# Router transposes taken from the unscaled rows, and the logits of a tile moved directly behind the next tile's products

## The chip, the cores and the metric

The kernel runs on one core of a Trainium2 chip. The metric is device time in microseconds (us) of one execution. Engines are called PE (TensorE matmul), PEld (its weight loads), DVE (VectorE), ACT (ScalarE), POOL (GpSimd) and SP (SyncE, which here only starts transfers). All data are fp32.

## What is computed

One layer of a recurrent decoder trunk, for a prompt of 512 tokens and 8 single-token samples (520 rows of 1024). After the mixer, the part that the change touches is this, per row:

```python
x = x + mix                                   # mix = concat(group A, group B) @ w_out
xn = x * rsqrt(mean(x * x) + EPS) * ln2_g     # RMSNorm
p_group = softmax(xn @ wg + bg)               # 4 groups
logits  = xn @ we + be                        # 4 x 8 experts
# top-1 group, top-2 experts in it, their weights, then the experts' gated MLPs
y = sum over the 2 experts of weight * ((silu(xn @ w1) * (xn @ w3)) @ w2)
x = x + y
```

The norm's factor `rsqrt(mean(x*x)+EPS)`, called RSTD below, is one number per row. It can therefore be applied to the row before the router's product, or to the row's 36 logits after it.

## The kernel before

Each engine has its own program, written by hand, and they meet only at semaphores. An engine runs its instructions strictly in the order written, so an instruction that waits holds up all that stand behind it. The part around the change is the last third of the mixer, and works on five tiles of rows in the order `TILE_ORDER = [0, 4, 1, 2, 3]`: tile 0 has 128 prompt rows, the second one has the 8 sample rows (the small tile), and then come three more of 128. The index `i` counts in this order, so `i = 1` is the small tile.

For each tile:

- PE makes the output product in two halves of 512 columns (`out_rows(i, 0)` and `out_rows(i, 1)`, L1551; L1399 for the small tile), each of 8 matmuls, which the profile records as 16.
- DVE adds each half from PSUM to the rows X (`residual`, L1245, and L1249 for the small tile, where a half takes four additions, since its product lies in four strips). Each half raises `s_opr`.
- ACT squares and sums the row (L793), takes the root (L795), DVE inverts it (`invert_root`, L892), and ACT writes the scaled row to XS (L797), which SP stores to DRAM for the experts' gathers.
- PE transposes the rows (`x2t`, L1374, 8 transposes into two PSUM banks), DVE copies them to XNT with the gain ln2_g (`evac_xt`, L887, two instructions).
- PE multiplies by the router's weights (`lg`, L1590, 8 matmuls, 36 columns), DVE adds the bias (L1262) and works out the tile's choice of experts (`route`, L1212 to L1237, small dependent steps).

When all five tiles are routed, PE counts the rows of each expert (`pos`, L1606), and DVE and POOL build tables from it, gather rows and begin the expert stage. That stage goes through 16 pairs of experts (L1629 and L1653), whose weights are streamed from DRAM into four slots. A slot is loaded again only once PE has used it.

`rotation()` gives every short-lived PSUM result one of three banks in order of use. `claim` waits until the former result of a bank has been read, `written` and `await_ps` hand a result over, and `read` and `await_read` give it back.

Of the kernel before, what the change touches and what calls it, by code (L numbers as in the profile page):

```python
# [21 lines left out]
ALU = mybir.AluOpType  # L22
# [3 lines left out]
P = 128  # L26
# [4 lines left out]
KD = D // P  # L31
# [30 lines left out]
def rotation():  # L62

    r = []
    for i in range(NT):
        r += [("xt", i, 0), ("xt", i, 1)]
    for name in ("xr", "fx"):
        for m in range(NH):
            r += [(name, m, 0), (name, m, 1)]
            if (name, m) == ("xr", 0):  # L70
                r += [("par", 0), ("par", 1)]
    for m in range(NH):
        r += [("q", m, 0), ("q", m, 1)]
        r += [(g, m, h) for g in ("gx", "ga") for h in range(2)]
    r += [("v", c) for c in TILE_ORDER]
    r += [("xtail",)]
    for s in range(8):
        r += [("gr" if s < 4 else "g", s % 4, 0), ("gr" if s < 4 else "g", s % 4, 1)]
        if s % 2 and s >= 3:
            r += [("mean", (s - 3) // 2)]  # L80
        if s == 6:
            r += [("ost", 0)]
    r += [("mean", 3), ("ost", 1), ("mean", 4), ("htail",)]
    for i in range(NT + 2):
        if i > 1:
            r += [("lg", i - 2)]
        if 1 <= i <= NT:
            r += [("x2t", i - 1, 0), ("x2t", i - 1, 1)]
    r += [("pos",)]
    return {name: (n % NR, n // NR) for n, name in enumerate(r)}  # L90

# [4 lines left out]
def build(nc, x_prompt, x_sample, state_hgrn, state_rglru, state_conv, lower_bounds, ln1_g, w_in,  # L96
# [14 lines left out]
    with ExitStack() as ctx:  # L111
# [538 lines left out]
        def _(act):  # L650
# [133 lines left out]
            for i, c in enumerate(TILE_ORDER):  # L784
                n = ROWS[c]
                act.wait_ge(s_opr, 2 * i + 2)
                if i == 0:
                    act.wait_ge(s_sout[0], 16 * 4)
                    act.wait_ge(s_sout[1], 16 * 4)
                if i >= 2:  # L790
                    act.wait_ge(s_xst, NT + i - 1)
                    act.wait_ge(s_xn[i % 2], 16 * (i // 2))
                act.activation(XS[0:n, i % 2, :], X[0:n, c, :], ACT.Square, accum_out=SSQ[0:n, c:c + 1]).then_inc(s_ssq, 1)  # L793
                act.wait_ge(s_ssq, NT + i + 1)
                act.activation(RSTD[0:n, c:c + 1], SSQ[0:n, c:c + 1], ACT.Sqrt, scale=1.0 / D, bias=EPSC[0:n, :]).then_inc(s_root, 1)  # L795
                act.wait_ge(s_rstd, NT + i + 1)
                act.activation(XS[0:n, i % 2, :], X[0:n, c, :], ACT.Copy, scale=RSTD[0:n, c:c + 1]).then_inc(s_xs, 1)  # L797
# [68 lines left out]
        def _(dve):  # L866
# [386 lines left out]


            dve.wait_ge(s_gain[1], 16)
            for i in range(NT + 2):
                if i < NT:
                    residual(i, 0)
                if i > 1:
                    ps = await_ps(dve, ("lg", i - 2))  # L1260
                    n = ROWS[TILE_ORDER[i - 2]]
                    read(dve.tensor_tensor(LG[0:n, i - 2, :], ps[0:n, 0:GROUPS + NE], RB[0:n, :], ALU.add), ("lg", i - 2))  # L1262
                if i < NT:
                    residual(i, 1)
                if 1 <= i <= NT:
                    evac_xt("x2t", i - 1, G2, TILE_ORDER[i - 1])
                if i < NT:
                    invert_root(NT + i, TILE_ORDER[i])
                if i > 1:
                    await_read(dve, ("lg", i - 2))  # L1270
                    route(i - 2, TILE_ORDER[i - 2])
            dve.sem_inc(s_oh, 1)


# [89 lines left out]
        def _(pe):  # L1364
            pe.wait_ge(s_const, 1)

            def transpose_rows(name, i, c):

                n = ROWS[c]
                xv = XS[0:n, i % 2, :].rearrange("t (p k) -> t k p", k=KD)  # L1370
                for j in range(2):
                    ps = claim(pe, (name, i, j))
                    for k in range(4):
# [2 lines left out]

            for i in range(NT):
                pe.wait_ge(s_xs, i + 1)
                transpose_rows("xt", i, i)
                bank, use = ROT[("xt", i, 1)]  # L1380
                pe.wait_ge(s_written[bank], use + 1)
                pe.sem_inc(s_xst, 1)
# [195 lines left out]
            pe.wait_ge(s_y, NH + 1)  # L1578
            out_rows(0, 0, part=1)
            out_rows(0, 1, part=1)  # L1580
            for i in range(NT + 2):
                if 0 < i < NT:
                    out_rows(i, 0)
                if i > 1:
                    c = TILE_ORDER[i - 2]
                    n = ROWS[c]
                    ps = claim(pe, ("lg", i - 2))
                    await_read(pe, ("x2t", i - 2, 1))
                    for k in range(KD):
                        ins = pe.matmul(ps[0:n, 0:GROUPS + NE], XNT[:, k, c * P:c * P + n], WR[:, k, :],  # L1590
                                        start=(k == 0), stop=(k == KD - 1))
                    written(ins, ("lg", i - 2))
                if 0 < i < NT:
                    out_rows(i, 1)
                if 1 <= i <= NT:
                    pe.wait_ge(s_xs, NT + i)
                    transpose_rows("x2t", i - 1, TILE_ORDER[i - 1])
                    bank, use = ROT[("x2t", i - 1, 1)]
                    pe.wait_ge(s_written[bank], use + 1)
                    pe.sem_inc(s_xst, 1)  # L1600


            ps = claim(pe, ("pos",))
# [122 lines left out]
```

## Time and profile before

| | us |
|---|---|
| median of 3 runs | 661.94 |
| lowest and highest | 661.4, 662.04 |
| span of the profiled execution, first to last instruction | 656.5 |
| PE busy | 510.5 (78%) |
| DVE busy | 230.2 (35%) |
| ACT busy | 142.6 (22%) |
| POOL busy | 79.2 (12%) |

The profile shows one execution, and all times in the sections below are on its own clock, from its first instruction. Its own time is its span, 656.5 us. The runs' median is 5.4 us longer, because it also holds what lies before the first and after the last instruction. A difference worked out inside the span is carried over to the median as it is.

### The profile page before, as it was taken

The numbers are of one execution on the slowest core, as the hardware profiler recorded it, in microseconds if no ns is written. First come the engines' busy times: TensorE is split into PE (matmuls) and PEld (weight loads), VectorE is DVE, ScalarE is ACT, GpSimd is POOL, SyncE is SP. The second block draws the span as 40 slices with busy tenths as digits, with TensorE's granted clock in tenths as the row PEclk, the third lists the DMA queues.
The fourth block names the chain that finished last, engine by engine and source line by source line (L and its number), as shares of the span: only waits on it lengthen the run. The fifth ranks groups of instructions, "written<-read, shape, count | busy, mean of one in ns | idle before, by whom it ended". The sixth has DMA issues, their size and how long they took to land. (4 is left out here: it accounts for less than half of the span.)

```text
span 656.5 us, 6560 instructions
## 1 busy us (share of the span) xinstructions
PE 510.5 (78%) x2320; PEld 296.6 (45%) x2320; DVE 230.2 (35%) x519; ACT 142.6 (22%) x267; POOL 79.2 (12%) x129
## 2 busy tenths in 40 slices
PE   3999999999999989999459839395684929478800
PEld 3788888358888733545333313132231313123200
DVE  3353112694987565233721111111020111101158
ACT  7211044704256352212100000000010000001123
POOL 4000000100211211000030111102011111101014
PEclk9899999999999979999559869788795969779955
DMA  9403110412341439210969999999999999969263
GB/s 300 151 0 129 57 72 12 152 53 77 100 165 64 144 122 308 116 44 22 342 230 331 375 376 337 388 336 394 336 369 376 355 379 331 398 198 381 82 280 130
DMA packets 90494, 144.62 MB, mean 220 GB/s; under 512 B 6489, under 2 KB 72197, under 8 KB 85856
## 3 DMA queue, kind: packets, MB, share of 16 engines
q1 hardware_dynamic: 79608, 100.57, 45.9%
q10 hardware_dynamic: 3888, 28.31, 10.6%
q0 software_dynamic: 6976, 15.44, 7.1%
q8 instruction: 14, 0.23, 0.2%
q14 instruction: 8, 0.07, 0.0%
HBM read 137.49 MB, written 15.10 MB: 232 GB/s over the span
## 5 line engine op out<-in xcount | busy, mean ns | idle before, releaser
L1390 PE MATMUL ps<-XNT,WC 128*128 128x260 f32 x640 | 144.8, 386 | 1.2 <-PE ps L1390 0.6
L1390 PEld LDWEIGHTS ps<-XNT,WC 128*128 128x128 f32 x640 | 121.9, 192 | 23.3 <-issue 4.0
L1629 PE MATMUL ps<-WC,XRC 128*64 128x512 f32 x128 | 69.0, 700 | 66.7 <-DMA GY<-in_exp_w 66.7
L1294 DVE TENSOR_TENSOR XRC<-ps,XRC 128x256 f32<-128x256 f32 x16 | 6.8, 424 | 184.2 <-ACT XRC L810 184.2
L1629 PE MATMUL ps<-GY,XRC 128*64 128x512 f32 x128 | 69.0, 701 | 0.0
L1629 PEld LDWEIGHTS ps<-WC,XRC 128*64 128x64 f32 x128 | 19.8, 162 | 107.7 <-issue 107.6
L1629 PE MATMUL ps<-SLOT,XRC 128*64 128x512 f32 x240 | 59.0, 617 | 2.4 <-DMA SLOT<-in_exp_w 2.4
L1551 PE MATMUL ps<-WC,GY 128*128 128x512 f32 x128 | 58.6, 611 | 1.0 <-DVE GY L1184 0.6
L810 ACT ACTIVATE XRC<-ps 128x256 f32<-128x256 f32 x16 | 6.1, 383 | 209.2 <-PE ps L1629 209.2
L609 POOL DMA_INDIRECT expert_rows<-T,SIDX x16 | 16.1, 1008 | 236.9 <-ACT T L824 220.1
L1551 PEld LDWEIGHTS ps<-WC,GY 128*128 128x128 f32 x128 | 24.4, 196 | 29.4 <-issue 28.2
L1629 PEld LDWEIGHTS ps<-SLOT,XRC 128*64 128x64 f32 x240 | 18.1, 142 | 37.4 <-issue 34.1
L1617 PE MATMUL ps<-IDENT,T 128*128 128x128 f32 x128 | 19.3, 299 | 14.0 <-DMA T<-xn_rows,GIDX 12.7
L1289 DVE TENSOR_TENSOR XRC<-ps,G 128x512 f32<-128x512 f32 x32 | 20.6, 685 | 25.8 <-PE ps L1617 25.8
L1653 PE MATMUL ps<-WC,XRC 128*64 128x512 f32 x128 | 28.9, 593 | 0.6 <-ACT XRC L814 0.6
L1653 PE MATMUL ps<-SLOT,XRC 128*64 128x512 f32 x120 | 28.9, 592 | 0.0
L1439 PE MATMUL ps<-WC,XNT 128*128 128x512 f32 x64 | 28.2, 596 | 0.3 <-DVE Vt L1022 0.3
L1299 DVE COPY T<-ps 128x512 f32<-128x512 f32 x16 | 11.1, 691 | 44.3 <-PE ps L1653 44.3
L1617 PEld LDWEIGHTS ps<-IDENT,T 128*128 128x128 f32 x128 | 16.8, 197 | 15.6 <-issue 13.7
L824 ACT ACTIVATE T<-ps 128x512 f32<-128x512 f32 x16 | 9.6, 597 | 64.7 <-issue 50.3
L1374 PE MATMUL ps<-IDENT,XS 128*128 128x128 f32 (+1 forms) x80 | 13.6, 320 | 10.4 <-ACT XS L669 10.3
L1629 PEld LDWEIGHTS ps<-GY,XRC 128*64 128x64 f32 x128 | 19.9, 163 | 0.0
(273 smaller groups left out, 587.7 us busy)
## 6 DMA issues: line engine op xcount, KB each, us to landing
SLOT<-in_exp_w SPq DMA_DIRECT2D x32, 1024.0 KB, 12.4
WC<-in_exp_w SPq DMA_DIRECT2D x18, 1024.0 KB, 13.3
GY<-in_exp_w SPq DMA_DIRECT2D x16, 1024.0 KB, 17.7
WC<-in_exp_w ACTq DMA_DIRECT2D x14, 1024.0 KB, 8.5
SLOT<-in_exp_w ACTq DMA_DIRECT2D x13, 1024.0 KB, 8.8
WC<-in_w_in SPq DMA_DIRECT2D x6, 2048.0 KB, 9.2
WC<-in_w_out SPq DMA_DIRECT2D x2, 2048.0 KB, 7.8
X<-in_x_prompt SPq DMA_DIRECT2D x4, 512.0 KB, 4.7
```

What stands on the lines that cost most here:

```text
L609: pool.indirect_dma_start(out=ye_dram, out_offset=bass.IndirectOffsetOnAxis(ap=SIDX[:, p, :].bitcast(U32), axis=0), in_=YO[p], in_offset=None,
L824: act.activation(YO[p][:, 0:512], PS[5][:, :], ACT.Copy).then_inc(s_ya, 1)
L1289: dve.tensor_tensor(XGT[p][:, 4 * j:4 * j + 4, :], PS[j][:, :].rearrange("p (k t) -> p k t", k=4), bc(G2[:, 4 * j:4 * j + 4], 2, P), ALU.m ...
L1294: dve.tensor_tensor(HG[p], PS[2 + p][:, FE:2 * FE], HS[p], ALU.mult).then_inc(s_hg, 1)
L1299: dve.tensor_copy(YO[p][:, 512:1024], PS[6][:, :]).then_inc(s_yd, 1)
L1374: ins = pe.transpose(ps[:, k * P:k * P + n], xv[:, 4 * j + k, :], IDENT[0:n, 0:n])
L1390: ins = pe.matmul(ps[:, 0:HALF], WC[:, j % 2, k, m * P:(m + 1) * P], XNT[:, k, hf * HALF:(hf + 1) * HALF], start=(k == 0), stop=(k == KD - 1))
L1439: ins = pe.matmul(ps[:, :], XNT[:, k, c * P:(c + 1) * P], WC[:, 1, k, :], start=(k == 0), stop=(k == KD - 1))
L1551: ins = pe.matmul(ps[:, :], rows, weights, start=(j == 0), stop=(j == 2 * NH - 1), skip_group_check=True)
L1617: ins = pe.transpose(PS[k // 4][:, (k % 4) * P:(k % 4 + 1) * P], xv[:, k, :], IDENT[:])
L1629: ins = pe.matmul(PS[2 + p][at:at + CAP, :], XGT[p][:, k, at:at + CAP], weights[two][0][:, k, :], start=(k == 0), stop=(k == KD - 1), tile ...
L1653: ins = pe.matmul(PS[5 + half][at:at + CAP, :], HT[p][:, j, at:at + CAP], weights[two][1][:, j, half * 512:(half + 1) * 512], start=(j == ...
```

## The change

Three things are done together.

1. PE transposes X itself and not the scaled copy XS. It waits for the two halves' additions (`s_opr`) instead of `s_xs`. ACT still writes XS, for the gathers, but no longer waits until PE has transposed XS (`s_xst`).
2. The factor RSTD goes on the logits: the bias addition becomes a `scalar_tensor_tensor`, logits times RSTD plus bias.
3. The order in PE's and DVE's programs: the transposes of tile `i-1` stand between the two product halves of tile `i` (before: behind the second), and its logits directly behind the second half of tile `i` (before: between the halves of tile `i+1`). DVE copies the transposes between its two additions of tile `i`, and routes tile `i-1` behind them (before: one tile later).

```diff
@@ rotation()
-    for i in range(NT + 2):
-        if i > 1:
-            r += [("lg", i - 2)]
-        if 1 <= i <= NT:
-            r += [("x2t", i - 1, 0), ("x2t", i - 1, 1)]
+    for i in range(NT):
+        r += [("x2t", i, 0), ("x2t", i, 1), ("lg", i)]
@@ ACT
                 if i >= 2:
-                    act.wait_ge(s_xst, NT + i - 1)
                     act.wait_ge(s_xn[i % 2], 16 * (i // 2))
@@ DVE
-            for i in range(NT + 2):
+            residual(0, 0)
+            residual(0, 1)
+            invert_root(NT, TILE_ORDER[0])
+            for i in range(1, NT + 1):
+                c = TILE_ORDER[i - 1]
+                n = ROWS[c]
                 if i < NT:
                     residual(i, 0)
-                if i > 1:
-                    ps = await_ps(dve, ("lg", i - 2))
-                    n = ROWS[TILE_ORDER[i - 2]]
-                    read(dve.tensor_tensor(LG[0:n, i - 2, :], ps[0:n, 0:GROUPS + NE], RB[0:n, :], ALU.add), ("lg", i - 2))
+                evac_xt("x2t", i - 1, G2, c)
                 if i < NT:
                     residual(i, 1)
-                if 1 <= i <= NT:
-                    evac_xt("x2t", i - 1, G2, TILE_ORDER[i - 1])
+                ps = await_ps(dve, ("lg", i - 1))
+                dve.wait_ge(s_rstd, NT + i)
+                read(dve.scalar_tensor_tensor(out=LG[0:n, i - 1, :], in0=ps[0:n, 0:GROUPS + NE], scalar=RSTD[0:n, c:c + 1],
+                                              in1=RB[0:n, :], op0=ALU.mult, op1=ALU.add), ("lg", i - 1))
                 if i < NT:
                     invert_root(NT + i, TILE_ORDER[i])
-                if i > 1:
-                    await_read(dve, ("lg", i - 2))
-                    route(i - 2, TILE_ORDER[i - 2])
+                await_read(dve, ("lg", i - 1))
+                route(i - 1, c)
@@ PE
-            for i in range(NT + 2):
-                if 0 < i < NT:
+            for i in range(1, NT + 1):
+                c = TILE_ORDER[i - 1]
+                n = ROWS[c]
+                if i < NT:
                     out_rows(i, 0)
-                if i > 1:
-                    c = TILE_ORDER[i - 2]
-                    n = ROWS[c]
-                    ps = claim(pe, ("lg", i - 2))
-                    await_read(pe, ("x2t", i - 2, 1))
-                    for k in range(KD):
-                        ins = pe.matmul(ps[0:n, 0:GROUPS + NE], XNT[:, k, c * P:c * P + n], WR[:, k, :],
-                                        start=(k == 0), stop=(k == KD - 1))
-                    written(ins, ("lg", i - 2))
-                if 0 < i < NT:
+                pe.wait_ge(s_opr, 2 * i)
+                transpose_rows("x2t", i - 1, c, X[0:n, c, :])
+                if i < NT:
                     out_rows(i, 1)
-                if 1 <= i <= NT:
-                    pe.wait_ge(s_xs, NT + i)
-                    transpose_rows("x2t", i - 1, TILE_ORDER[i - 1])
-                    bank, use = ROT[("x2t", i - 1, 1)]
-                    pe.wait_ge(s_written[bank], use + 1)
-                    pe.sem_inc(s_xst, 1)
+                ps = claim(pe, ("lg", i - 1))
+                await_read(pe, ("x2t", i - 1, 1))
+                for k in range(KD):
+                    ins = pe.matmul(ps[0:n, 0:GROUPS + NE], XNT[:, k, c * P:c * P + n], WR[:, k, :],
+                                    start=(k == 0), stop=(k == KD - 1))
+                written(ins, ("lg", i - 1))
```

The lines behind the change move up by one to four places; where both kernels are named, the line is that of the kernel meant. The order of instructions is shown at four places. First PE, from the small tile's products to those of the tile behind it. Before (ps6 and ps7 are the two halves of the small tile's product, ps1 and ps2 hold the transposes of tile 0, ps0 its logits):

```order
L1399 MATMUL ps6<-WC,GY 8x512 x8
L1399 MATMUL ps7<-WC,GY 8x512 x8
L1374 MATMUL ps1<-IDENT,XS 128x128 x4
L1374 MATMUL ps2<-IDENT,XS 128x128 x4
L1551 MATMUL ps4<-WC,GY 128x512 x8
L1590 MATMUL ps0<-WR,XNT 128x36 x8
L1551 MATMUL ps5<-WC,GY 128x512 x8
```

After:

```order
L1398 MATMUL ps6<-WC,GY 8x512 x8
L1373 MATMUL ps1<-IDENT,X 128x128 x4
L1373 MATMUL ps2<-IDENT,X 128x128 x4
L1398 MATMUL ps7<-WC,GY 8x512 x8
L1592 MATMUL ps0<-WR,XNT 128x36 x8
L1550 MATMUL ps4<-WC,GY 128x512 x8
L1373 MATMUL ps1<-IDENT,X 128x8 x4
```

The logits of tile 0 stood behind a half of a 128-row product, and now stand ahead of it, behind half of the small tile's product.

Second, PE at the end of the products. Before (ps4 and ps5 are the halves of the last tile's product):

```order
L1551 MATMUL ps4<-WC,GY 128x512 x8
L1590 MATMUL ps0<-WR,XNT 128x36 x8
L1551 MATMUL ps5<-WC,GY 128x512 x8
L1374 MATMUL ps1<-IDENT,XS 128x128 x4
L1374 MATMUL ps2<-IDENT,XS 128x128 x4
L1590 MATMUL ps0<-WR,XNT 128x36 x8
L1374 MATMUL ps1<-IDENT,XS 128x128 x4
L1374 MATMUL ps2<-IDENT,XS 128x128 x4
L1590 MATMUL ps0<-WR,XNT 128x36 x8
```

After:

```order
L1592 MATMUL ps0<-WR,XNT 128x36 x8
L1550 MATMUL ps4<-WC,GY 128x512 x8
L1373 MATMUL ps1<-IDENT,X 128x128 x4
L1373 MATMUL ps2<-IDENT,X 128x128 x4
L1550 MATMUL ps5<-WC,GY 128x512 x8
L1592 MATMUL ps0<-WR,XNT 128x36 x8
L1373 MATMUL ps1<-IDENT,X 128x128 x4
L1373 MATMUL ps2<-IDENT,X 128x128 x4
L1592 MATMUL ps0<-WR,XNT 128x36 x8
```

The transposes of the last tile but one (`i = 3`) stood behind the last product half, and now stand ahead of it.

Third, DVE at the small tile. Before, from the first addition of the small tile:

```order
L1249 TENSOR_TENSOR X<-ps6,X 8x512 x4
L1249 TENSOR_TENSOR X<-ps7,X 8x512 x4
L887 TENSOR_TENSOR XNT<-ps1,G2 128x4x128
L887 TENSOR_TENSOR XNT<-ps2,G2 128x4x128
L892 RECIPROCAL RSTD<-RSTD 8x1
```

After:

```order
L1245 TENSOR_TENSOR X<-ps6,X 8x512 x4
L883 TENSOR_TENSOR XNT<-ps1,G2 128x4x128
L883 TENSOR_TENSOR XNT<-ps2,G2 128x4x128
L1245 TENSOR_TENSOR X<-ps7,X 8x512 x4
L1265 SCALAR_TENSOR_TENSOR Vt<-ps0,RSTD,RB 128x36
```

The copies of tile 0's transposes moved ahead of the second half's four additions; the first half's four still stand ahead of them.

Fourth, DVE at the end, between the last steps of one tile's `route` and the first of the next (Vt holds the logits and the tables). Before:

```order
L1233 TENSOR_TENSOR Vt<-Vt 128x32
L1237 TENSOR_TENSOR Vt<-Vt 128x32
L1262 TENSOR_TENSOR Vt<-ps0,RB 128x36
L887 TENSOR_TENSOR XNT<-ps1,G2 128x4x128
L887 TENSOR_TENSOR XNT<-ps2,G2 128x4x128
L1212 COPY Vt<-Vt 128x4
```

After:

```order
L1229 TENSOR_TENSOR Vt<-Vt 128x32
L1233 TENSOR_TENSOR Vt<-Vt 128x32
L883 TENSOR_TENSOR XNT<-ps1,G2 128x4x128
L883 TENSOR_TENSOR XNT<-ps2,G2 128x4x128
L1265 SCALAR_TENSOR_TENSOR Vt<-ps0,RSTD,RB 128x36
L1208 COPY Vt<-Vt 128x4
```

In both, the copies of the last tile's transposes stand behind a whole `route`: before that of `i = 2`, now that of `i = 3`.

## Rows read from the trace of the kernel before

**Rows 1.** The page: busy time and share by engine, and granted TensorE clock in tenths.

```profile
PE 510.5 (78%) x2320; PEld 296.6 (45%) x2320; DVE 230.2 (35%) x519; ACT 142.6 (22%) x267; POOL 79.2 (12%) x129
...
PEclk9899999999999979999559869788795969779955
```

**Rows 2.** Timeline of PE, 253 to 292 us (start, duration, engine, line, tiles).

```profile
253.66 3.62 PE L1399 MATMUL ps<-WC,GY 128*8 128x512 f32 x32
257.40 1.16 PE L1374 MATMUL ps<-IDENT,XS 128*128 128x128 f32 x8
258.71 7.10 PE L1551 MATMUL ps<-WC,GY 128*128 128x512 f32 x16
265.65 1.87 PE L1590 MATMUL ps<-WR,XNT 128*128 128x36 f32 x16
267.36 7.11 PE L1551 MATMUL ps<-WC,GY 128*128 128x512 f32 x16
...
290.21 1.05 PE L1374 MATMUL ps<-IDENT,XS 128*128 128x128 f32 x8
291.42 7.11 PE L1551 MATMUL ps<-WC,GY 128*128 128x512 f32 x16
```

**Rows 3.** Timeline of DVE at the small tile; in brackets its idle time before.

```profile
253.77 0.69 DVE L1245 TENSOR_TENSOR X<-ps,X 128x512 f32<-128x512 f32 x1 [2.64 <-PE ps L1551]
256.00 0.17 DVE L892 RECIPROCAL RSTD<-RSTD 128x1 f32<-128x1 f32 x1 [1.54 <-ACT RSTD L795]
256.08 5.70 DVE L1249 TENSOR_TENSOR X<-ps,X 8x512 f32<-8x512 f32 x8
261.81 1.29 DVE L887 TENSOR_TENSOR XNT<-ps,G 128x512 f32<-128x512 f32 x2
```

**Rows 4.** Timeline of PE from the last products to the count of rows.

```profile
309.24 1.95 PE L1590 MATMUL ps<-WR,XNT 128*128 128x36 f32 x16 [1.18 <-DVE XNT L887]
311.02 1.38 PE L1374 MATMUL ps<-IDENT,XS 128*128 128x128 f32 x8
314.57 3.60 PE L1590 MATMUL ps<-WR,XNT 128*128 128x36 f32 x16 [2.17 <-DVE XNT L887]
322.20 0.98 PE L1606 MATMUL ps<-Vt,LTRI 128*128 128x192 f32 x2 [4.04 <-DVEq L1272]
```

**Rows 5.** Timeline of DVE in the same stretch.

```profile
307.21 0.69 DVE L1245 TENSOR_TENSOR X<-ps,X 128x512 f32<-128x512 f32 x1 [6.75 <-PE ps L1551]
...
309.44 0.16 DVE L892 RECIPROCAL RSTD<-RSTD 128x1 f32<-128x1 f32 x1 [0.35 <-ACT RSTD L795]
...
313.03 0.20 DVE L1262 TENSOR_TENSOR Vt<-ps,RB 128x36 f32<-128x36 f32 x1
313.14 1.28 DVE L887 TENSOR_TENSOR XNT<-ps,G 128x512 f32<-128x512 f32 x2
```

**Rows 6.** Timeline of ACT: the last scaled tile.

```profile
309.64 1.15 ACT L797 ACTIVATE XS<-X,RSTD 128x1024 f32<-128x1024 f32 x1 [0.23 <-DVE RSTD L892]
```

**Rows 7.** Timeline of PE: two of its waits elsewhere, and products at the lower clock.

```profile
235.39 1.05 PE L1504 MATMUL ps<-XS,QS 128*32 128x512 f32 x4 [1.96 <-DVE XS L1108]
...
240.34 5.23 PE L1551 MATMUL ps<-WC,GY 128*128 128x512 f32 x8
...
365.61 8.78 PE L1629 MATMUL ps<-SLOT,XRC 128*64 128x512 f32 x32 [2.39 <-DMA SLOT<-in_exp_w]
```

**Rows 8.** Windows: busy us (instructions) of PE, PEld, DVE, ACT, POOL; granted clock, DMA share, GB/s.

```profile
236.70:243.40 6.70, 5.84 (x12) 2.78 (x11) 3.95 (x10) 3.70 (x7) 0.34 (x1) 0.50 0.16 49
...
311.80:341.00 29.20, 12.07 (x80) 10.34 (x78) 14.18 (x69) 1.89 (x4) 3.76 (x6) 0.50 0.83 275
...
366.40:369.70 3.30, 3.30 (x10) 0.98 (x8) 0.00 (x0) 0.00 (x0) 1.25 (x2) 0.50 1.04 405
```

**Rows 9.** The page's groups: PE in the expert stage (busy, mean ns, idle before).

```profile
L1629 PE MATMUL ps<-WC,XRC 128*64 128x512 f32 x128 | 69.0, 700 | 66.7 <-DMA GY<-in_exp_w 66.7
```

**Rows 10.** Timeline of SP's queue: the first weights for a used slot.

```profile
349.48 2.89 SPq L439 DMA_DIRECT2D SLOT<-in_exp_w  x3
```

More of the change, by code:

```diff
@@ L1365, in _, with transpose_rows @@
             pe.wait_ge(s_const, 1)
-            def transpose_rows(name, i, c):
+            def transpose_rows(name, i, c, rows):
                 n = ROWS[c]
-                xv = XS[0:n, i % 2, :].rearrange("t (p k) -> t k p", k=KD)
+                xv = rows.rearrange("t (p k) -> t k p", k=KD)
                 for j in range(2):
@@ L1378, in _ @@
                 pe.wait_ge(s_xs, i + 1)
-                transpose_rows("xt", i, i)
+                transpose_rows("xt", i, i, XS[0:ROWS[i], i % 2, :])
                 bank, use = ROT[("xt", i, 1)]
```

## The prediction

> **What bounds the kernel now.** I began with the page: PE is busy for 510.5 of 656.5 us, and no other engine is over half [rows 1]. The clock row shows that PE does not always run at full clock: the tenths fall to 5 in the two slices from 311 to 344 us among others, just where the products of the mixer end [rows 1]. A share over the whole span says little here, so I read the timelines of PE, DVE and ACT side by side for the stretch that the diff touches, 253 to 323 us. It falls in two. From 253.66 us to about 307 us PE sets the pace: its pieces follow each other without a gap (7.10 us for a product half, 1.87 us for a tile's logits, 1.16 us for its transposes), with one pause of 0.12 us, from 253.66 + 3.62 = 257.28 to 257.40 [rows 2]. Whatever is added to PE there moves everything behind it. From 307.21 us, when DVE begins the last addition, to 322.20 us, when PE begins to count the experts' rows, a chain through DVE sets the pace and PE waits for it: 1.18, 2.17 and 4.04 us [rows 4, 5].
>
> Behind 322.20 us comes the expert stage. PE waits in it 66.7 us for weights [rows 9], so transfers bound it; but these transfers start from PE: the first load for a used slot is issued at 349.48 us [rows 10], behind PE's first expert pass, which needs the gathered rows and so the count at 322.20. I therefore take a shift of the count to pass on in full to the end.
>
> **The change, part by part, up to the last product.** From 253.66 us to the end of the last product half, both kernels have the same product halves and the logits of the first three tiles in the order. Two things differ.
>
> *One more tile of transposes.* Those of i = 3 stood behind the last half, where PE has idle time, and now stand ahead of it, where PE has none. From one such block to the product behind it takes 291.42 - 290.21 = 1.21 us [rows 2]. That is +1.21 us. They read X and not XS; the shape is the same, so I take the same price.
>
> *A new wait at the small tile.* The logits of tile 0 need its transposes copied to XNT by DVE. Before, a product half of 6.94 us (258.71 to 265.65) lay between transposes and logits, and the copies (261.81 + 1.29 = 263.10) were done long before PE came to the logits [rows 2, 3]. Now only half of the small tile's product lies there, 3.62 / 2 = 1.81 us [rows 2]. PE: first half of the small tile until 253.66 + 1.81 = 255.47, transposes 1.21 (tile 0's additions ended at 253.77 + 0.69 = 254.46 [rows 3], so the new wait on them costs nothing), second half 1.81, free at 258.49. DVE: it is held until 256.00 by ACT's root, then has the four additions of the small tile's first half, which stand ahead of the copies. The eight together, to the next instruction, take 261.81 - 256.08 = 5.73 us, so four take 2.87 and end at 258.95; the copies take 1.29 [rows 3] and end at 260.24. From the end of the copies to the first logits there are 314.57 - 313.14 - 1.28 = 0.15 us [rows 4, 5]. So PE starts the logits at 260.39 and has waited 1.90 us. Queued behind are all its remaining product halves. Bounds: the wait is no shorter than 1.6 us even if changing between the small tile's matmuls and transposes costs PE 0.3 us (the waits fill with that, and the sum stays), and each of the DVE terms is a measured duration of the same instruction.
>
> Removed: the pause of 0.12 us, as the transposes no longer wait for XS. Sum up to the last product: 1.21 + 1.90 - 0.12 = **+2.99 us**.
>
> At the other tiles no wait arises. The copies of a tile's transposes have a product half of 6.94 us beside them, and DVE's work for a tile (additions, copies, routing of about 3.6 us) is far below the 16 us that PE needs for one. ACT's scaled rows are now only for the gathers, which start behind the count.
>
> **From the last product to the count.** Let R be the start of DVE's last addition. Before, R = 307.21 and the count begins at R + 14.99 [rows 4, 5]. After: the root is inverted at R + 2.23 (309.44 - 307.21). Then DVE routes i = 3: as before for i = 2, 313.03 - 309.44 = 3.59 us, to R + 5.82. Its logits are there by then: PE starts them directly behind the product and needs 1.95 us. The last tile's transposes, which before had to wait for ACT's scaled rows (309.64 + 1.15 = 310.79 [rows 6]) and began at 311.02 [rows 4], can now begin behind these logits at about R + 1.8. But nobody waits for them sooner: the copies stand behind the route on DVE, in both kernels. Copies 1.28 + 0.15 us to R + 7.25, logits 3.60 us, as they ran at half clock before (granted clock 0.50 from 311.8 to 341 us, against 1.87 us at full clock [rows 2, 4, 8]) to R + 10.85, and from there to the count 322.20 - 314.57 - 3.60 = 4.03 us [rows 4]: R + 14.88. **-0.11 us**. The path has the same members as before; the removed scaling was hidden behind a route. The multiply-add for the bias addition (0.20 us for 128x36 [rows 5]) is one instruction for one, on this path once; the trace has no such instruction from PSUM, so I bound its extra between 0 and 0.2 us (double) and take 0, as size and memory are those of the addition. If the last logits ran at full clock, 1.73 us would be gained; PE's wait ahead of them grows from 2.17 to about 4 us, so I keep half clock.
>
> Without any effect on the clock the sum is 2.99 - 0.11 = +2.88 us.
>
> **The clock at the new wait.** After PE's wait of 1.96 us that ended at 235.39 the granted clock fell to 0.50 (1.2 GHz) and stayed there from 236.7 to 243.4 us; after the wait of 1.18 us that ended at 309.24 it was 0.50 from 311.8 us on; after the 2.39 us that ended at 365.61 it was 0.50 from 366.4 to 369.7 us [rows 4, 7, 8]. Each of these three waits between pieces of work was followed by it; the long waits for weights in the expert stage say nothing about short ones. The new wait, 1.90 us, is of that size, and directly behind it come the thin logits. What it costs: in the short case, as at 366.4, 3.3 to 3.4 us at half rate, so 1.7 us. In the long case, as at 236.7, the logits take 3.60 in place of 1.87 (+1.73) and a half product's 8 records take 5.23 in place of 7.10 / 2 = 3.55 (+1.68) [rows 2, 4, 7], together 3.4 us. I take the short case, since dense products without a gap follow as they did at 365.61, while at 235 us there were more waits.
>
> A rule speaks the other way. The Trainium skill, TensorE: Matmul & The Clock Gate, section "Why this matters for your kernels", holds that only longer pauses than this one bring the lower clock. By it nothing would be lost here. This case's trace does not agree: the clock fell behind pauses of 1.96 and 1.18 us.
>
> Sum: 2.88 + 1.7 = **+4.6 us**, 661.94 + 4.6 = 666.5 us.
>
> **The rivals.**
>
> *The wait keeps the clock.* Then +2.88, 664.8 us. For it: the clock did not fall in the stretches from 253 to 307 us in which thin logits stood between products. Against it: no pause of more than 0.12 us stood beside them there, and the three rows above.
>
> *The clock falls for long.* +2.88 + 3.4 = +6.3, 668.2 us. For it: the logits directly behind the wait would run at half rate, and are thin. Chance below that of the short case.
>
> *No change.* The delay is taken up further on, which needs a place where the count's consumers wait for something that does not move with it. The weights loaded ahead would be that, were they late; but those of the second half are issued behind the last additions and move with them, and from then on slots are loaded behind PE's use [rows 10]. 661.9 us, within 0.2%.
>
> *Faster.* One mechanism: PE has the full clock between the last product and the first expert pass. Its work there, from 311.8 to 341 us, ran at a granted clock of 0.50 and took 12.07 us [rows 8]: the last logits, the count, the tables' matmuls and the transposes of the first gathered rows, nearly all of it on the chain. At full clock it takes up to half, 6.0 us less. With the clock kept at the small tile as well that gives 2.88 - 6.0 = -3.1, 658.8 us; it decides once more than 2.9 us of the half come back. For it: the logits of i = 3 and the last transposes now follow the last product without a pause, where PE had a wait of 1.18 us [rows 4]. Against it: DVE's route then keeps PE idle for about 4 us, longer than before.
>
> **How the numbers follow.** Clock falls, short: 0.48. Long: 0.26. Clock kept: 0.12. No change: 0.08. Faster: 0.06. Slower by over 0.2% (1.3 us, about what a measurement of this kernel tells from none) are the first three, 0.86. The range from 664.0 to 668.8 takes in 664.8, 666.5 and 668.2 with 0.6 to 0.8 us beside them for the bounds of the added terms, and leaves out about 0.16.
>
> **What would show it.** In the profile of the changed kernel PE should stand idle for about 1.9 us ahead of the first L1592, released by DVE XNT; the granted clock should be 0.50 for a few us from about there; the last product half should end near 311.8 us (307.2 + 2.99 + 1.7), and the count begin near 326.8; from the last addition to the count there should be 14.9 us as before. The prediction is wrong if that wait is under 1 us, if the clock holds, if the last stretch is shorter by more than 1 us, or if the expert stage does not start later by as much as the count.

## The result, and the profile after

| | us |
|---|---|
| changed kernel, median of 8 runs | 665.82 (662.08 to 668.47) |
| kernel before, median of its 8 runs | 661.45 (658.46 to 663.01) |
| ratio, with its 95% interval | 1.0077 (1.0048 to 1.0105) |

The changed kernel is slower: 0.77%, or 4.4 us between the medians. From run to run the kernel before varies by 4.6 us and the changed one by 6.4 us, so a single execution says little about the time. The profile says more, because one stretch can be measured in it that holds all that changed: from the start of the small tile's product (L1399, now L1398) to the start of the count (L1606, now L1600). In the kernel before that is 322.20 - 253.66 = 68.54 us [rows 2, 4]. What lies ahead of it is the same in both kernels and takes 253.7 to 257.2 us in the executions profiled here. The span of an execution is 1.7 to 1.9 us shorter than its time in the runs of the changed kernel. So what lies outside the span explains only some 1.8 us of the 5.4 us between the profiled span of the kernel before (656.5 us) and its median; for the rest, that execution was one of the shortest.

The profiled execution of the changed kernel took 662.08 us, the fastest of its eight, with a span of 660.3 us. First its page, the busy times and the granted clock:

```profile
PE 510.4 (77%) x2320; PEld 296.6 (45%) x2320; DVE 230.3 (35%) x519; ACT 142.6 (22%) x267; POOL 79.2 (12%) x129
...
PEclk9899999999999979999559969789695969879955
```

PE's work is the same to 0.1 us [rows 1]: nothing was added or taken away, only waiting. Next PE's timeline at the small tile, which answers to [rows 2]:

```profile
254.40 1.90 PE L1398 MATMUL ps<-WC,GY 128*8 128x512 f32 x16
256.23 1.16 PE L1373 MATMUL ps<-IDENT,X 128*128 128x128 f32 x8
257.32 1.90 PE L1398 MATMUL ps<-WC,GY 128*8 128x512 f32 x16
261.10 1.95 PE L1592 MATMUL ps<-WR,XNT 128*128 128x36 f32 x16 [1.88 <-DVE XNT L883]
262.88 7.11 PE L1550 MATMUL ps<-WC,GY 128*128 128x512 f32 x16
...
285.55 1.05 PE L1373 MATMUL ps<-IDENT,X 128*128 128x128 f32 x8
286.43 7.03 PE L1550 MATMUL ps<-WC,GY 128*128 128x512 f32 x16
...
301.95 1.05 PE L1373 MATMUL ps<-IDENT,X 128*128 128x128 f32 x8
302.84 7.03 PE L1550 MATMUL ps<-WC,GY 128*128 128x512 f32 x16
```

The transposes of tile 0 stand between the two halves of the small tile's product, and ahead of the logits (L1592) PE stands idle for 1.88 us, released by DVE's copies. Further down a block of transposes takes 286.43 - 285.55 = 0.88 us to the next product, where it took 1.21 us before. DVE at the same place, against [rows 3]:

```profile
256.82 2.82 DVE L1245 TENSOR_TENSOR X<-ps,X 8x512 f32<-8x512 f32 x4
259.67 1.29 DVE L883 TENSOR_TENSOR XNT<-ps,G 128x512 f32<-128x512 f32 x2
260.88 2.83 DVE L1245 TENSOR_TENSOR X<-ps,X 8x512 f32<-8x512 f32 x4
```

The copies (L883) are queued behind the small tile's first four additions, as the order had it. Then the end of the stretch on PE, against [rows 4]:

```profile
311.41 1.12 PE L1373 MATMUL ps<-IDENT,X 128*128 128x128 f32 x8
317.17 3.60 PE L1592 MATMUL ps<-WR,XNT 128*128 128x36 f32 x16 [4.63 <-DVE XNT L883]
324.79 0.98 PE L1600 MATMUL ps<-Vt,LTRI 128*128 128x192 f32 x2 [4.02 <-DVEq L1271]
```

And on DVE, against [rows 5]:

```profile
309.91 0.69 DVE L1241 TENSOR_TENSOR X<-ps,X 128x512 f32<-128x512 f32 x1 [5.80 <-PE ps L1550]
311.62 0.26 DVE L1265 SCALAR_TENSOR_TENSOR Vt<-ps,RSTD,RB 128x36 f32<-128x36 f32 x1 [1.02 <-PE ps L1592]
...
315.73 1.29 DVE L883 TENSOR_TENSOR XNT<-ps,G 128x512 f32<-128x512 f32 x2
```

The last tile's transposes were ready at 311.41 + 1.12 = 312.53 us, and DVE copied them from 315.73 on, behind a route. From the last addition to the count it is 324.79 - 309.91 = 14.88 us, against 14.99 before. The whole stretch is 324.79 - 254.40 = 70.39 us, 1.85 us longer than before. The granted clock stayed at 1.00 around the wait in this execution. It did not in all, as the experiments show.

### The profile page after: what moved, and what is told of

Read it like the earlier page. It is cut to its first block and busy times, and to the rows that moved or that the text cites. A ratio compares the mean times of both kernels' runs of the same rounds, so it can differ in the third digit from the quotient of the medians.

```text
span 660.3 us, 6560 instructions
## 1 busy us (share of the span) xinstructions
PE 510.4 (77%) x2320; PEld 296.6 (45%) x2320; DVE 230.3 (35%) x519; ACT 142.6 (22%) x267; POOL 79.2 (12%) x129
## 5 line engine op out<-in xcount | busy, mean ns | idle before, releaser
L1623 PE MATMUL ps<-WC,XRC 128*64 128x512 f32 x128 | 70.5, 714 | 68.5 <-DMA GY<-in_exp_w 68.5
L1623 PE MATMUL ps<-GY,XRC 128*64 128x512 f32 x128 | 70.6, 714 | 0.0
L1647 PE MATMUL ps<-WC,XRC 128*64 128x512 f32 x128 | 28.9, 593 | 0.6 <-ACT XRC L810 0.6
L1438 PEld LDWEIGHTS ps<-WC,XNT 128*128 128x128 f32 x64 | 11.9, 190 | 16.0 <-issue 14.9
```

The source lines that it names most:

```text
L1438: ins = pe.matmul(ps[:, :], XNT[:, k, c * P:(c + 1) * P], WC[:, 1, k, :], start=(k == 0), stop=(k == KD - 1))
L1623: ins = pe.matmul(PS[2 + p][at:at + CAP, :], XGT[p][:, k, at:at + CAP], weights[two][0][:, k, :], start=(k == 0), stop=(k == KD - 1), tile ...
L1647: ins = pe.matmul(PS[5 + half][at:at + CAP, :], HT[p][:, j, at:at + CAP], weights[two][1][:, j, half * 512:(half + 1) * 512], start=(j == ...
```

## The experiments

Times are medians, ratios are to the kernel before on the same chip. "The stretch" is that from the small tile's product to the count, in the one profiled execution of each kernel.

| kernel | us | before, same chip | ratio (95%) | stretch, us |
|---|---|---|---|---|
| before | 661.45 | | | 68.54 |
| changed | 665.82 | 661.45 | 1.0077 (1.0048 to 1.0105) | 70.39 |
| after_again | 666.1 | 661.24 | 1.0075 (1.0046 to 1.0105) | 73.76 |
| after_third | 665.5 | 661.72 | 1.0056 (1.0032 to 1.008) | 70.41 |
| e1_unscaled_only | 660.76 | 661.38 | 0.9988 (0.997 to 1.0006) | 67.10 |
| e2_order_only | 663.95 | 661.38 | 1.0048 (1.0027 to 1.007) | 72.04 |
| e3_copies_first | 661.14 | 661.38 | 0.9994 (0.9975 to 1.0014) | 68.49 |
| e4_no_own_wait | 660.66 | 661.38 | 0.9994 (0.9975 to 1.0013) | 67.60 |
| e8_filled_wait | 663.74 | 661.24 | 1.0039 (1.0022 to 1.0057) | 70.34 |
| e7_longer_wait | 669.26 | 661.24 | 1.0128 (1.0103 to 1.0153) | 76.83 |
| e6_both | 661.49 | 661.24 | 1.001 (0.9992 to 1.0027) | 64.62 |
| e9_store_on_act | 657.15 | 661.72 | 0.9932 (0.9907 to 0.9957) | 64.61 |
| e10_before_store | 661.57 | 661.72 | 0.9986 (0.9964 to 1.0008) | 68.55 |
| e11_scaled_again | 662.22 | 661.55 | 1.0015 (0.9989 to 1.0041) | 69.61 |

### Which half of the change costs: e1 and e2

e1 keeps the old order and takes the unscaled rows alone:

```diff
 the kernel before, order kept
-                    pe.wait_ge(s_xs, NT + i)
-                    transpose_rows("x2t", i - 1, TILE_ORDER[i - 1])
-                    bank, use = ROT[("x2t", i - 1, 1)]
-                    pe.wait_ge(s_written[bank], use + 1)
-                    pe.sem_inc(s_xst, 1)
+                    pe.wait_ge(s_opr, 2 * i)
+                    transpose_rows("x2t", i - 1, c, X[0:ROWS[c], c, :])
```

On DVE the logits are multiplied by RSTD with the bias addition, in the old place.

> The kernel before, with the transposes taken from X and the factor put on the logits, but in the old order. My theory (the order makes the loss: a wait of 1.9 us ahead of tile 0's logits, in part of the executions the lower clock behind it): no wait at the small tile, and each of the three blocks of transposes among the products about 0.3 us shorter, as PE no longer waits for its own transposes there; 0.9 to 1.1 us less than before, 660.5. Rival (reading X or the multiply-add is what costs): this kernel is 3 to 5 us slower than before, like the changed one.

Measured: 660.76 us, ratio 0.9988 (0.997 to 1.0006), a stretch of 67.10 us. There is no loss in this half. The 0.6 us of gain are within the noise; in the trace the stretch is 1.44 us shorter, 0.4 more than expected, and in this execution part of the last logits ran at the higher clock (2.28 us in place of 3.60).

e2 is the other half, the new order with the scaled rows and the plain addition:

```diff
 the changed kernel
-                pe.wait_ge(s_opr, 2 * i)
-                transpose_rows("x2t", i - 1, c, X[0:n, c, :])
+                pe.wait_ge(s_xs, NT + i)
+                transpose_rows("x2t", i - 1, c, XS[0:n, (i - 1) % 2, :])
```

ACT waits in it until DVE has copied the transposes before it writes XS again.

> The changed kernel with the transposes again from the scaled rows XS and the bias addition as before: only the order is new. My theory: DVE's order is what holds tile 0's logits back, so PE stands idle for the same 1.9 us in sum, now split in two (about 1.1 us for the scaled rows ahead of the transposes, the rest ahead of the logits); the time is that of the changed kernel within 1 us, 4 to 5 us above before. Rival (reading X costs): 3 us or more faster than the changed kernel.

Measured: 663.95 us, ratio 1.0048 (1.0027 to 1.007). A loss came with the order alone. Its size is neither mine (4 to 5 us above before) nor the rival's: it is 2.6 us, where the changed kernel has 3.8 to 4.9, and the two intervals overlap. The wait of about 1.9 us was there, but in one piece ahead of the transposes and not split as I had expected. PE's timeline:

```profile
256.80 1.91 PE L1397 MATMUL ps<-WC,GY 128*8 128x512 f32 x16
260.54 1.16 PE L1372 MATMUL ps<-IDENT,XS 128*128 128x128 f32 x8 [1.84 <-ACT XS L794]
261.63 3.60 PE L1397 MATMUL ps<-WC,GY 128*8 128x512 f32 x16
265.16 1.98 PE L1591 MATMUL ps<-WR,XNT 128*128 128x36 f32 x16
```

A window behind the wait, with the columns of [rows 8]:

```profile
261.80:265.00 3.20, 3.20 (x16) 0.34 (x8) 1.54 (x3) 0.00 (x0) 0.00 (x0) 0.50 1.10 360
```

PE waited 1.84 us for ACT's scaled rows. Behind it the granted clock was 0.50, and the small tile's second half took 3.60 us where the first had taken 1.91. That is the fall of the clock behind a short wait, for about 3.4 us (from about 261.7 to 265.1 us), at a price of about 1.7 us.

### The wait itself: e3, e7 and e8

e3 moves tile 0's copies on DVE and nothing else:

```diff
 the changed kernel, DVE, at i = 1
-                residual(1, 0)
-                evac_xt("x2t", 0, G2, c)
+                evac_xt("x2t", 0, G2, c)
+                residual(1, 0)
                 residual(1, 1)
```

> The changed kernel, but DVE copies tile 0's transposes ahead of the small tile's first four additions. My theory: PE's wait ahead of tile 0's logits falls from 1.88 us to under 0.2 us, no low clock can follow there, and the time is that of before within 0.8 us (661 to 662). Rival (the rest of the loss arises in the expert stage, whatever the small tile does): 2 to 3 us stay, 663.5 to 664.5.

Measured: 661.14 us, ratio 0.9994 (0.9975 to 1.0014), a stretch of 68.49 us. PE's timeline at the small tile:

```profile
258.50 1.90 PE L1402 MATMUL ps<-WC,GY 128*8 128x512 f32 x16
260.33 1.97 PE L1596 MATMUL ps<-WR,XNT 128*128 128x36 f32 x16
262.14 7.11 PE L1554 MATMUL ps<-WC,GY 128*128 128x512 f32 x16
```

The logits (L1596) follow the product without a wait, and the whole loss is gone. This settles the place: nothing in the expert stage adds a loss of its own.

e7 makes the wait longer, with three additions of 128x512 on DVE whose result nobody reads:

```diff
 the changed kernel, DVE, at i = 1
+                    for _ in range(3):
+                        rstep(dve.tensor_tensor(T[:, 1, 4, :], flat, flat, ALU.add))
                 evac_xt("x2t", i - 1, G2, c)
```

`flat` is a view of the tile RESET as 128x512; the line that makes it is left out here.

> The changed kernel with three idle additions of 128x512 (about 0.7 us each) on DVE ahead of the copies of tile 0's transposes, so that PE's wait there grows from 1.9 to about 4.0 us. My theory: the 2.1 us pass on in full, and the lower clock now follows in every execution, for 1.7 us or more: 2.5 to 4 us above the changed kernel. Rival (the wait is taken up further on): under 1 us above it.

Measured: 669.26 us, 3.2 to 3.8 us above the changed kernel in its three measurements. PE's timeline:

```profile
257.58 1.90 PE L1402 MATMUL ps<-WC,GY 128*8 128x512 f32 x16
263.43 3.60 PE L1596 MATMUL ps<-WR,XNT 128*128 128x36 f32 x16 [3.94 <-DVE XNT L883]
266.83 9.65 PE L1554 MATMUL ps<-WC,GY 128*128 128x512 f32 x16
276.41 1.04 PE L1377 MATMUL ps<-IDENT,X 8*128 8x8 f32 x8
```

The wait is 3.94 us, 2.06 more. The logits took 3.60 us and the product half behind them 9.65: half clock again, which here began within the wait, and the stretch is 76.83 us, 6.44 longer than in the first profiled execution of the changed kernel, whose clock held. Of that 2.06 us are the wait, 4.2 us the logits and the product half at the lower clock, and 0.2 us lie ahead of the count. The difference of the medians is more than the added wait alone, so the wait was not taken up further on.

e8 keeps the wait and fills it with two matmuls whose result nobody reads:

```diff
 the changed kernel, PE, at i = 1
                 ps = claim(pe, ("lg", i - 1))
+                    for _ in range(2):
+                        pe.matmul(PS[B_OS][:, :], GY[:, 0, 0:P], WC[:, 0, 0, :], start=True, stop=True, skip_group_check=True)
                 await_read(pe, ("x2t", i - 1, 1))
```

> The changed kernel with two extra 512-column matmuls, whose result nobody reads, put into PE's wait ahead of tile 0's logits (1.8 us of work in 1.9 us of wait). If the clock's fall behind the wait is a part of the loss: PE has no pause there, the clock stays at 2.4 GHz, and the time is 0.8 to 1.7 us below the changed kernel's of the same chip. If the clock plays no part: within 0.5 us of the changed kernel.

Measured: 663.74 us, ratio 1.0039 (1.0022 to 1.0057). PE's timeline, with the two extra matmuls at L1592:

```profile
260.14 1.90 PE L1398 MATMUL ps<-WC,GY 128*8 128x512 f32 x16
261.98 1.98 PE L1592 MATMUL ps<-WC,GY 128*128 128x512 f32 x4
263.84 1.98 PE L1595 MATMUL ps<-WR,XNT 128*128 128x36 f32 x16
```

The time is 2.4 us below the changed kernel on the same chip (after_again, below), and the stretch is 70.34 us, as long as the changed kernel's without a fall. The logits start hardly earlier (6.62 us behind the start of the small tile's product, against 6.70 us), so the direct delay is the same, and what the filling gave back points to the clock. The difference is more than the 0.8 to 1.7 us that I expected. By it the clock makes about half of the loss in the mean over executions. But the intervals of the two ratios overlap, so the size is uncertain.

### How often the clock falls: after_again and after_third

Both are the changed kernel, with nothing edited.

> The changed kernel itself once more, to see how its time and its clock behind the new wait vary from execution to execution. My theory (1.9 us of wait in every execution, the lower clock behind it in some): 3 to 4 us above before in the median; the wait of 1.9 us ahead of tile 0's logits is there again whatever the clock does. Rival (a fixed cost): the same shift in every execution, and no execution with 1.2 GHz behind the wait.

> The changed kernel a third time. Two executions have been profiled so far: one kept 2.4 GHz behind the wait, the other ran 6.8 us at 1.2 GHz and lost 3.4 us there. My theory (the same wait, and the lower clock in more than half of the executions): 1.88 us of wait again, and a last product that ends either 55.5 us behind the start of the small tile's product, or 57.2 or 58.9 us behind it. Median 3 to 5 us above before.

Measured: 666.1 and 665.5 us. The wait was 1.88 us in all three profiled executions. In after_again the clock fell behind it. PE's timeline, then the window behind the wait (columns of [rows 8]):

```profile
257.18 1.90 PE L1398 MATMUL ps<-WC,GY 128*8 128x512 f32 x16
260.97 3.15 PE L1592 MATMUL ps<-WR,XNT 128*128 128x36 f32 x16 [1.88 <-DVE XNT L883]
263.92 9.28 PE L1550 MATMUL ps<-WC,GY 128*128 128x512 f32 x16
273.13 1.04 PE L1373 MATMUL ps<-IDENT,X 8*128 8x8 f32 x8
```

```profile
261.50:268.20 6.70, 6.70 (x18) 4.25 (x18) 5.04 (x22) 2.59 (x4) 0.00 (x0) 0.50 0.95 351
```

Logits of 3.15 us in place of 1.95, and a product half of 9.28 in place of 7.11. The stretch is 73.76 us, 3.37 longer than in the first execution. In after_third the clock held and the stretch was 70.41 us. So one execution in three fell, which is less than the "more than half" that I had written down. The times point higher: 4.4, 4.9 and 3.8 us over before, where a stretch of +1.85 us with a third of 3.4 would give 3.0. Three profiles are too few to settle the share.

The mean granted clock of every execution, profiled or not, says more. Over 24 executions of the changed kernel it is 0.8823 in the mean, against 0.8841 over 96 of the kernel before, 0.8839 over the 12 of e8, and 0.8768 over the 6 of e7. At half clock the mean falls by half of the time spent there, and steady work loses the same half. So my estimate of the clock's price is the difference times the time: 1.2 us (with an interval of about 1 us to either side) for the changed kernel, 0.1 us for e8 and 4.8 us for e7, where the trace showed 4.2. So these means too speak for a fall behind the wait in some executions, and give no sign of it where the wait is filled. The two sizes for its part of the loss, this 1.2 us and the 2.4 us of e8, are both uncertain. With 1.2 us, some 1 to 2 us of the 3.8 to 4.9 have no place that a trace shows, and e8 too is 0.7 us further above before than its stretch says. That stays open.

### The shorter blocks of transposes: e4

```diff
 the kernel before, PE and ACT
                     transpose_rows("x2t", i - 1, TILE_ORDER[i - 1])
-                    bank, use = ROT[("x2t", i - 1, 1)]
-                    pe.wait_ge(s_written[bank], use + 1)
-                    pe.sem_inc(s_xst, 1)
-                    act.wait_ge(s_xst, NT + i - 1)
+                    await_read(act, ("x2t", i - 2, 1))
```

> The kernel before without PE's wait for its own transposes and the signal behind it; ACT waits instead until DVE has copied them. My theory: each block of transposes among the products is about 0.3 us shorter (0.9 in place of 1.2 us from its start to the next product), the last product ends 0.9 us earlier, 660.5 us. Rival (the shorter blocks of the changed kernel come from reading X): the blocks stay at 1.2 us and the time stays.

Measured: 660.66 us, ratio 0.9994 (0.9975 to 1.0013), not to be told from before. The trace tells it:

```profile
292.52 1.05 PE L1374 MATMUL ps<-IDENT,XS 128*128 128x128 f32 x8
293.41 7.03 PE L1551 MATMUL ps<-WC,GY 128*128 128x512 f32 x16
```

These transposes read XS, and the block takes 0.89 us. The 0.2 to 0.3 us by which each block got shorter in the changed kernel come from the removed handshake, in which PE waited for its own transposes before it went on. The stretch is 67.60 us, 0.94 shorter.

### Using what the change makes possible: e6, e9, e10 and e11

The last tile's transposes are ready long before DVE takes them. e6 moves the copies ahead of the route, and has the edit of e3 too:

```diff
 the changed kernel, DVE, at i = NT - 1 (with e3's edit at i = 1)
                 invert_root(NT + i, TILE_ORDER[i])
+                evac_xt("x2t", NT - 1, G2, TILE_ORDER[NT - 1])
                 route(i - 1, c)
 at i = NT
-                evac_xt("x2t", NT - 1, G2, c)
```

> The changed kernel with two of DVE's steps moved: tile 0's copies ahead of the small tile's first additions (as in the run before), and the last tile's copies ahead of the route of the tile before it, since its transposes are ready some 3 us after the last product. My theory: the last logits run beside that route, the stretch from the last addition to the count falls from 14.9 to 11.6 us, and the time is 2.5 to 3.5 us below before (658 to 659). Rival (the expert stage starts when its weights are there, not at the count): the count comes earlier, the end does not, 661.

Measured: 661.49 us, ratio 1.001 (0.9992 to 1.0027). The stretch fell to 64.62 us, and from the last addition to the count it is 11.0 us, as my theory said, but the time did not fall: the rival had the right time, but not the right cause, for PE waits first for gathered rows and not for weights. The count comes early, and PE then waits 9.67 us for the gathered rows. The timeline of PE, then that of POOL, then that of SP's queue:

```profile
320.60 0.98 PE L1606 MATMUL ps<-Vt,LTRI 128*128 128x192 f32 x2 [5.34 <-DVEq L1277]
337.86 1.97 PE L1617 MATMUL ps<-IDENT,T 128*128 128x128 f32 x8 [9.67 <-DMA T<-xn_rows,GIDX]
```

```profile
330.02 1.12 POOL L621 DMA_INDIRECT T<-xn_rows,GIDX  x1 [0.95 <-POOL GIDX L618]
```

```profile
322.66 5.29 SPq L389 DMA_DIRECT2D WC<-in_exp_w  x1
```

POOL issued the first gather at 330.02 us, and PE could begin on the rows at 337.86, 7.8 us later. In the changed kernel (PE, then POOL) it is 4 us:

```profile
338.08 1.96 PE L1611 MATMUL ps<-IDENT,T 128*128 128x128 f32 x8 [5.72 <-DMA T<-xn_rows,GIDX]
```

```profile
334.20 1.12 POOL L621 DMA_INDIRECT T<-xn_rows,GIDX  x1 [0.95 <-POOL GIDX L618]
```

What is in the way are the weights of the second half, 6 MB, whose last transfer SP issues from 322.66 to 327.95 us. The gather is issued 2.1 us behind the end of that; in the changed kernel and in the kernel before it is 6.4 us. A window behind the gather's issue shows the DMA engines fully busy (columns of [rows 8], the DMA share is the last but one):

```profile
330.00:335.00 5.00, 0.00 (x0) 0.00 (x0) 0.00 (x0) 0.00 (x0) 2.37 (x3) 0.50 1.03 380
```

e9 lets them go earlier. They stood on SP behind the store of the last tile's scaled rows; this store goes to ACT's queue:

```diff
 the kernel e6
-            for i, c in enumerate(TILE_ORDER):
+            for i, c in enumerate(TILE_ORDER[:NT - 1]):
                 sp.wait_ge(s_xs, NT + i + 1)
 ACT, behind the last tile's scaling
+            act.wait_ge(s_xs, 2 * NT)
+            act.dma_start(xn_dram[c * P:c * P + n, :], XS[0:n, i % 2, :]).then_inc(s_xn[i % 2], 16)
```

> The kernel of the last run (both of DVE's steps moved), and in addition the last tile's scaled rows are stored from ACT's queue, so that SP issues the weights of the second half about 3.7 us earlier, right behind the last addition. Theory (in the run before, the gathered rows had to wait for these weights in the queues, so the earlier count was lost): PE's wait ahead of the gathered rows falls from 9.7 to 6 us, and the time falls to 2.5 to 3.5 us below before, 658 to 659. Rival (the gathers are slow for another reason): PE's wait stays at 9 us and more, 661.

Measured: 657.15 us, ratio 0.9932 (0.9907 to 0.9957). This kernel beats both, by 4.6 us over before and by more than 8 over the changed one; I had expected 2.5 to 3.5 us. Its count is where e6 had it, and the rows are there in time (PE, POOL, SP's queue):

```profile
320.78 0.98 PE L1607 MATMUL ps<-Vt,LTRI 128*128 128x192 f32 x2 [4.85 <-DVEq L1278]
333.76 1.97 PE L1618 MATMUL ps<-IDENT,T 128*128 128x128 f32 x8 [5.40 <-DMA T<-xn_rows,GIDX]
```

```profile
330.20 1.12 POOL L621 DMA_INDIRECT T<-xn_rows,GIDX  x1 [0.95 <-POOL GIDX L618]
```

```profile
319.37 4.16 SPq L389 DMA_DIRECT2D WC<-in_exp_w  x1
```

From the issue of the gather to PE's first transpose it is 3.6 us, with the weights' last transfer issued by 323.53 us. The window behind the issue, to set against that of e6:

```profile
330.00:334.00 4.00, 0.24 (x1) 0.24 (x2) 0.00 (x0) 0.00 (x0) 2.37 (x3) 0.50 0.37 120
```

The DMA engines are busy for 0.37 of it, where they were busy throughout in e6. The edit moves the store to another queue too, but the gather is issued at the same time as in e6 (330.20 and 330.02 us), so the store did not hold it up. From the count to the end of the span it is 335.2 us, against 339.7 in e6.

e10 puts the same edit, the store on ACT's queue, on the kernel before.

> The kernel before with only that store moved to ACT. Theory (before, the gathers start 1.7 us behind their issue and so are not held up by the weights): the weights come 3.7 us earlier and nothing else moves, 661 within 0.8 us. Rival (the weights' queue bounds the start of the expert stage in the kernel before too): 2 to 3 us faster than before.

Measured: 661.57 us, ratio 0.9986 (0.9964 to 1.0008), a stretch of 68.55 us. With the late count of the kernel before, the weights' place in the queues is worth nothing that can be measured.

e11 takes the unscaled rows out of e9, with the same edit as in e2.

> The fastest kernel so far (both of DVE's steps moved, last store on ACT), but transposed from the scaled rows and with the plain bias addition again. My theory (the unscaled rows are worth something only once DVE takes their transposes as soon as they are there): PE waits 1.8 us for the scaled rows at the small tile, in part of the executions with the lower clock behind it, and the last transposes, their copies and so the count come 2.1 us later; 4 to 5 us above that kernel, 661 to 662. Rival (the order and the early weights alone make the gain): within 1 us of it, 657 to 658.

Measured: 662.22 us, ratio 1.0015 (0.9989 to 1.0041). It is 5.1 us above e9, which ran on another chip; against the kernel before on its own chip e11 is 0.7 us slower and e9 4.6 us faster. PE at the small tile and at the end:

```profile
259.52 1.16 PE L1379 MATMUL ps<-IDENT,XS 128*128 128x128 f32 x8 [1.84 <-ACT XS L794]
...
314.91 1.97 PE L1379 MATMUL ps<-IDENT,XS 128*128 128x128 f32 x8 [1.96 <-ACT XS L794]
317.76 3.60 PE L1598 MATMUL ps<-WR,XNT 128*128 128x36 f32 x16 [0.88 <-DVE XNT L885]
```

PE waits 1.84 us for scaled rows at the small tile and 1.96 us at the end, and there the transposes and the last logits then run at half clock (1.97 and 3.60 us, against 1.12 and 2.44 in e9). At the small tile the clock held in this execution. The stretch is 69.61 us, 5.00 longer than in e9. So the unscaled rows are worth about 5 us here, but only in an order in which DVE takes the transposes as soon as they are ready.

## Why the prediction was right, point by point

- **The new wait.** Forecast 1.90 us ahead of tile 0's logits, released by DVE's copies behind the small tile's additions. Measured 1.88 us in all three profiled executions; e3 takes it away and with it the loss.
- **The extra block of transposes.** Forecast +1.21 us, with "the same price" as before. This term was mis-sized. The change also removes PE's wait for its own transposes from every block, which I had listed as a removed wait of ACT's and not priced on PE. The new block costs 0.89 us (301.95 to 302.84), and the three others, for which I had allowed no change, got shorter by 1.31 - 1.09, 1.19 - 0.96 and 1.21 - 0.88 us, 0.78 us together. With the pause of 0.12 us gone and 0.07 us more for tile 0's logits, the stretch up to the last addition grew by 0.89 - 0.78 + 1.88 - 0.12 + 0.07 = 1.94 us; the trace has 55.51 - 53.55 = 1.96, where I had 2.99. e4 shows the handshake to be the cause.
- **From the last addition to the count.** Forecast 14.88 us, measured 14.88. The removed scaling was hidden behind a route, as said. The multiply-add took 0.26 us against 0.20 for the addition, inside the bounds.
- **The clock.** The mechanism was right: a fall behind a wait under 2 us is seen in after_again (1.88 us) and in e2 (1.84 us), and its long form cost 3.37 us, forecast 3.4. What was off is its share. I gave a fall 0.74 of the chance and took the short case as the likeliest; the changed kernel's three profiled executions show no fall, the long one, and no fall. Of the signs that I had named for being wrong, one (the clock holds) is met by two of these three. In the same way the count was to begin near 326.8 us and began at 324.79. The forecast of 4.6 us was therefore the sum of a direct term that was 1.0 us too large (2.88 for 1.85) and a clock term that is a mean over executions and not a fixed price: 1.2 us by the mean clocks, 2.4 by e8, forecast 1.7. That it came out near the measured 4.4 us is partly luck.
- **The rule of the Trainium skill** (TensorE: Matmul & The Clock Gate, "Why this matters for your kernels"). By it no clock would be lost behind this wait. In two of the three profiled executions that is so, in one it is not, and the filled wait of e8 was 2.4 us faster. The measurement decides: the rule does not hold for every execution.
- **The pass to the end.** Forecast in full. From the count to the end of the span it is 334.3 us before, and 335.5, 337.1 and 335.7 in the changed kernel's three executions. No part of the delay is seen to be taken up. That this part is longer than before says little: in e1, e3, e4 and e10, whose counts come no later, it is 335.5 to 337.0 us too, so it varies by more than the difference. The medians of e3 and e7 show the passing on: without the wait no loss, with a longer wait a larger one. e6 shows that the converse does not hold: an earlier count gained nothing until the weights went earlier too.

## What to carry to other kernels

When work is moved closer to the work that feeds it, look at the shortest tile first: its product covers only 1.8 us where the others cover 6.9, and the engine in between works in the order written. An input that was ready earlier was worth nothing here until its consumer's place in the order was moved too: the same change is a loss of 4.4 us in one order of DVE's and part of a gain of 4.6 us in another. And before a chain is shortened, ask what large transfer was timed to be over when it ends.

## What the runs showed of the hardware

- PE waiting for a semaphore that its own transposes raise cost 0.2 to 0.3 us for a block of eight (e4): for 128 rows 0.89 us to the next product without it, 1.21 us with it.
- The granted clock fell to 0.50 (1.2 GHz) behind a wait of 1.88 us in one of three profiled executions of the same code, for about 6.8 us (after_again). Behind waits of 1.84 us it fell in e2, for about 3.4 us, and held in e11. In the wait of 3.94 us of e7 it fell too, and cost 4.2 us.
- A gather of rows issued while weights were still on their way (DMA share 1.03 behind it, e6) took 7.8 us until PE could use the rows, against 3.6 us when the weights had been issued 4.4 us earlier (0.37, e9).
